# Four blocks of the V projection between the later S5 chunk states, and S5 scan steps in other places of VectorE's program

**Trace summary.** The page is one execution under the profiler, slowest core; times in us unless marked ns, Lnnn a source line. Parts: engine busy times, 40 slices in busy tenths (PEclk is TensorE's granted clock), DMA queues, the critical chain, the costliest instruction groups (busy, mean ns, idle before and its releaser), DMA issues.

```text
span 2056.2 us, 38117 instructions; the slowest of 8 cores (2044.1 to 2056.2 us)
## 1 busy us (share of the span) xinstructions
PE 1931.8 (94%) x13512; PEld 1064.9 (52%) x13512; DVE 1233.3 (60%) x2676; ACT 920.0 (45%) x1847; POOL 156.2 (8%) x203
## 2 busy tenths in 40 slices
PE   1687999999999999999999999998999999999996
PEld 0244445554555555555555545554555555555553
DVE  6876788962664475576462688884366324343447
ACT  3865743454466334334066574455437530302123
POOL 1001101001000011011000100100000000000000
PEclk9888999999999999999999999999999999999998
DMA  9744444317541566676446321201763132222104
GB/s 189 156 109 91 62 64 58 62 55 148 91 112 23 84 110 118 122 134 115 71 145 162 55 43 22 42 27 59 152 128 76 23 60 42 42 42 42 28 15 165
DMA packets 156458, 171.85 MB, mean 84 GB/s; under 512 B 7728, under 2 KB 151216, under 8 KB 156144
## 3 DMA queue, kind: packets, MB, share of 16 engines
q0 software_dynamic: 91728, 99.40, 31.2%
q1 hardware_dynamic: 33184, 51.76, 7.9%
q10 hardware_dynamic: 31360, 18.26, 3.4%
HBM read 225.32 MB, written 32.96 MB: 126 GB/s over the span
## 4 chain that ended last, share of the span: by engine, by line
PE 80%; DVE 8%; DMA 4%; issue 4%; ACT 2%; ACTq 0%; DVEq 0%; POOL 0%; POOLq 0%; SPq 0%
PE ps L346 57%; PE ps L347 8%; PE ps L494 6%; DVE sb_arena L1262 4%; PE ps L560 3%; PE ps L582 2%; PE ps L473 2%; DMA sb_wts<-w_in 2%; DMA sb_wts<-w_ada 1%; PE ps L368 1%; DVE sb_bB L1262 1%; DMA sb_x<-xT 1%; PE ps L357 1%; DVE sb_bB L1492 1%; DMA sb_arena<-Bic 1%
## 5 line engine op out<-in xcount | busy, mean ns | idle before, releaser
L346 PE MATMUL ps<-sb_hb,sb_wts 128*128 128x416 bf16 (+3 forms) x4480 | 902.8, 342 | 28.7 <-DVE sb_bA L1350 13.4
L346 PEld LDWEIGHTS ps<-sb_hb,sb_wts 128*128 128x128 bf16 x4480 | 431.9, 99 | 380.9 <-issue 48.5
L1324 DVE SCALAR_TENSOR_TENSOR sb_x<-ps,sb_mod,sb_x 128x416 f32<-128x416 f32 (+1 forms) x400 | 248.1, 641 | 163.8 <-PE ps L347 163.3
L346 PE MATMUL ps<-sb_bB,sb_wts 128*128 128x416 bf16 (+1 forms) x1680 | 332.3, 338 | 1.9 <-DVE sb_x L1324 1.9
L346 PE MATMUL ps<-sb_bA,sb_wts 128*128 128x416 bf16 (+1 forms) x1680 | 332.3, 338 | 1.3 <-ACT sb_bA L1148 1.3
L1034 ACT ACTIVATE sb_tb<-ps 128x416 bf16<-128x416 f32 (+1 forms) x320 | 157.5, 514 | 341.4 <-PE ps L347 317.3
L346 PEld LDWEIGHTS ps<-sb_bB,sb_wts 128*128 128x128 bf16 x1680 | 164.2, 98 | 130.6 <-issue 2.3
L346 PEld LDWEIGHTS ps<-sb_bA,sb_wts 128*128 128x128 bf16 x1680 | 163.8, 98 | 129.1 <-issue 1.5
L347 PE MATMUL ps<-sb_hb,sb_wts 128*128 128x416 bf16 (+3 forms) x640 | 218.1, 341 | 0.0
L999 ACT ACTIVATE sb_hb<-sb_x 128x416 bf16<-128x416 f32 (+1 forms) x200 | 96.1, 536 | 173.5 <-DVE sb_x L1324 153.9
L1262 DVE TENSOR_TENSOR sb_arena<-sb_arena,sb_s5c 128x1024 f32<-128x1024 f32 (+2 forms) x152 | 150.2, 997 | 14.7 <-DVE sb_arena L1262 0.5
(11 more groups left out here) (156 smaller groups left out, 1769.4 us busy)
## 6 DMA issues: line engine op xcount, KB each, us to landing
sb_wts<-w_ff POOLq DMA_DIRECT2D x64, 512.0 KB, 8.9
sb_wts<-w_ada POOLq DMA_DIRECT2D x48, 512.0 KB, 9.8
sb_wts<-w_in POOLq DMA_DIRECT2D x40, 512.0 KB, 10.2
sb_x<-xT SPq DMA_DIRECT2D x8, 1664.0 KB, 17.6
sb_wts<-tctab POOLq DMA_DIRECT2D x16, 640.0 KB, 4.3
xs<-sb_x SPq DMA_DIRECT2D x4, 1664.0 KB, 6.1
sb_x<-xs SPq DMA_DIRECT2D x4, 1664.0 KB, 20.3
yT<-sb_x SPq DMA_DIRECT2D x4, 1664.0 KB, 6.4
```

The lines of the kernel that those rows point to most:

```text
L346: h.matmul(bank[:, 0:tn], lhsT=wts[:, s, k, 128 * mm:128 * mm + 128], rhs=bufk(src, k, t0, tn), start=(k == 0), stop=False)
L1324: done(h.scalar_tensor_tensor(out=x[:, m, 0:hc], in0=p[:, 0:hc], scalar=mod[:, gate + m, 0:1], in1=x[:, m, 0:hc], op0=ALU.mult, op1=ALU.ad ...
```

**Old kernel.**

| | before |
|---|---|
| time, median of 3 runs | 2059.9 us |
| span of the profiled execution (slowest core) | 2056.2 us |
| TensorE busy | 1931.8 us, 94% |
| VectorE busy | 1233.3 us, 60% |
| ScalarE busy | 920.0 us, 45% |
| chain that ended last, by engine | TensorE 80%, VectorE 8%, DMA 4%, issue 4%, ScalarE 2% |
| TensorE busy in 1136.8 to 1157.8 us (chunk states, second layer) | 15.95 of 21.00 us |
| TensorE busy in 1157.8 to 1218.6 us (V, second layer) | 60.80 of 60.80 us |
| TensorE busy in 1408 to 1465 us (S5 output, second layer) | 53.21 of 57.00 us |

**Reference program.**

```python
pu, pv, ps, pga, pgb = split(h @ w_in)           # 1024 columns each
u = gelu(pu)
v = rmsnorm(gelu(pv), g_v)                       # needs the sum of squares of whole rows of V
mixed = causal_chunk_mix(v, w_spatial, b_spatial)  # 128x128 lower triangle per chunk and head group
y_a = u * mixed
y_b, h_last = s5_branch(ps, ...)                 # h_t = a_bar*h_{t-1} + b_bar*x_t, y = Re(C h) + D x, gelu, GLU
merged = sigmoid(pga) * y_a + sigmoid(pgb) * y_b
x = x + gt1 * (merged @ w_out)
x = x + gt2 * (square(relu(h2 @ w_ff1)) @ w_ff2)
```

**Modification.** TensorE does the first four of the 17 blocks of V's first half after chunks 3, 4, 5 and 6 of the chunk states, and ScalarE evaluates each behind the copies of its chunk; the squares of three of them follow at the start of V's own stage. VectorE masks the mixing matrices in `v_finish` instead of ahead of the scan, and makes one scan step in `v_finish` while ScalarE takes the root, one more ahead of U and four between U's halves. ScalarE copies running state `i` ahead of gate A's unit 3i+3 instead of 3i+9, and the rest in gate B accordingly, with none behind it.

```diff
+EARLY = (3, 4, 5, 6)
         def states(l):                       # TensorE
+            s = weights(("V", l, 0))
...
+                if k in EARLY:
+                    v_block(l, s, 0, EARLY.index(k))
...
+        def v_block(l, s, cb, i):
+            rows = 128 if i < 16 else 16
+            bank = banks.take(e, act_done, ("V", l, cb, i))
+            for k in range(8):
+                ins = h.matmul(bank[0:rows, :], lhsT=hb[:, k * NT + i * 128:k * NT + i * 128 + rows], rhs=wts[:, s, k, :],
+                               start=(k == 0), stop=(k == 7))
+            ins.then_inc(mm_done.sem, mm_done.one(("V", l, cb, i)))
+
         def v_half(l, cb):
             s = weights(("V", l, cb))
-            for i in range(17):
...
+            for i in range(0 if cb else len(EARLY), 17):
+                v_block(l, s, cb, i)
...
         # ScalarE, states(l): behind the copies of chunk k
+                if k in EARLY:
+                    v_gelu(l, 0, EARLY.index(k))
...
         # ScalarE, v_stage(l)
-            before = None
+            for i in range(len(EARLY) - 1):
+                v_square(l, 0, i)
+            before = (0, len(EARLY) - 1)
...
         def ga_stage(l):
-                if n >= 9 and n % 3 == 0:
-                    state_copy(l, n // 3 - 3)
+                if n >= 3 and n % 3 == 0:
+                    state_copy(l, n // 3 - 1)
...
         def gb_half(l, half):
-                if n % 2 and n + 20 * half < 39:
-                    state_copy(l, 11 + 10 * half + n // 2)
+                if n % 2 and (half == 0 or n > 1):
+                    state_copy(l, 13 + 9 * half + n // 2)
...
             kernel_evac(l, 1)
-            state_copy(l, 30)
-            state_copy(l, 31)
...
-        def v_finish(l):                     # VectorE
+        def v_finish(l, chain):
+            mask_matrices(l)
             e.wait_ge(act_done, act_done.at(("vq", l, 1, 16)))
...
+            advance(chain, 1)
             e.wait_ge(act_done, act_done.at(("vr", l)))
...
             sample_states(l)
-            mask_matrices(l)
             chain = scan(l)
             advance(chain, 33)
             mod_due()
             advance(chain, 33)
             mod_due()
-            v_finish(l)
+            v_finish(l, chain)
+            advance(chain, 1)
             u_half(l, 0, chain)
             mod_due()
+            advance(chain, 4)
             u_half(l, 1, chain)
```

More of the change, by code:

```diff
@@ L1049, in states, with v_gelu @@
                          ("Q", l, k, q))
+                if k in EARLY:
+                    v_gelu(l, 0, EARLY.index(k))
+        def v_gelu(l, cb, i):
+            e.wait_ge(mm_done, mm_done.at(("V", l, cb, i)))
+            p = pst_of["V", l, cb, i]
+            c = slice(512 * cb, 512 * cb + 512)
+            if i < 16:
+                if i == 8 and cb == 0:
+                    e.wait_ge(ss_st, ss_st.at(l))
+                done(h.activation(out=vtm[:, 1024 * i + 512 * cb:1024 * i + 512 * cb + 512], in_=p[:, :], func=AF.Gelu_apprx_tanh),
+                     ("vg", l, cb, i))
+            else:
+                e.wait_ge(dve_done, dve_done.at(("wc", l, 1, 8)))
+                for j in range(2):
+                    e.wait_ge(tab_st[j], tab_st[j].at(("tc", l)))
+                done(h.activation(out=vs32[:, c], in_=p[0:16, :], func=AF.Gelu_apprx_tanh), ("vg", l, cb, i))
+                done(h.activation(out=vs_bf[:, c], in_=p[0:16, :], func=AF.Gelu_apprx_tanh), ("vgb", l, cb))
+            act_done.now["V", l, cb, i] = act_done.n
         def v_square(l, cb, i):
@@ L1060, in v_stage @@
                 e.wait_ge(dve_done, dve_done.at(("wc", 0, 1, 8)))
-            before = None
+            for i in range(len(EARLY) - 1):
+                v_square(l, 0, i)
+            before = (0, len(EARLY) - 1)
             for cb in range(2):
[L1063 to L1080, removed]
+                for i in range(0 if cb else len(EARLY), 17):
+                    v_gelu(l, cb, i)
+                    v_square(l, *before)
                     before = (cb, i)
```

**Predicted.** The prediction took two nearly level paths, TensorE's matmuls and VectorE's scan, to bound the kernel around the change. It summed 5 us from the scan's end and 1 us kept of the chunk states to 2054 us, between 2043 and 2062.

**Effect.** New time over old: 1.0045, so close to no change.

The changed kernel is slower: it took 2067.7, 2068.6 and 2071.6 us, 1.0045 times the kernel before (95% interval 1.0031 to 1.0060), about 9 us. In some executions of either kernel one die runs at a lower clock; those are left out of every time and ratio here, and so the plain median of 2127.5 us is not the kernel's time. I had predicted 2054 us, with 2043 to 2062 as range.

What follows compares the result with a forecast made beforehand.

Steps and rivals of the forecast that it cites:

- let the issue catch up: Chunk states: four V blocks, 7.2 us per layer, fill TensorE's 11.7 us of stalls; V ends about 5 to 6 us earlier.
- take it back: U's first mix: reciprocal about 1 us later, TensorE there about 5 us earlier and waiting; at most 1 us per layer kept.
- the surer gain: Scan's end: six steps moved into VectorE's waits save 5.4 us per layer behind U, removing most of TensorE's 5.2 us wait.
- issue stalls that stay: Chunk states, slower case: scan starts 7.2 us later per layer, extra steps buy back about two thirds; about 2066 us.

**Why the prediction was wrong.**

The main cause of the outcome is VectorE's work ahead of gate A, the projection that follows U on TensorE. From the last chunk state to the end of U, VectorE's scan and TensorE's V and U run nearly level. The change shortened TensorE's path there and put six more scan steps (104 instead of 98) on VectorE's. The steps, with ScalarE's earlier copies of the running states but without any V block, made the time 1.0029 times that before (1.0020 to 1.0038), 6 of the 9 us. The V blocks alone came to 1.0011 (0.9995 to 1.0026), not clear of no change: their gain vanished in a wait of 11.5 us for VectorE. The two excesses add up to 0.0040 of the 0.0045 measured, within these intervals.

Point by point:

- That V blocks between the chunk states would let the issue catch up was right. The issue stalls fell from 11.7 to 5.7 us on the slowest cores, and V ended 6.6 and 5.3 us earlier in the two layers, where 5 to 6 was forecast.
- That U's first mix (TensorE's first product with the scaled mixing matrices) would take it back, because the reciprocal of V's norms stands behind 66 scan steps, was right in mechanism and too small. At most 1 us per layer was to be kept; 1.4 us was kept in the first layer and 2.0 us lost in the second. The reciprocal was to come about 1 us later; it came 0.7 us later in the first layer and 3.2 us in the second (medians over the cores). And the wait's second price was left out: TensorE stood still for 7.13 us, the granted clock fell from 1.00 to 0.50, and the next seven matmuls took 3.19 instead of 1.67 us.
- The step that failed is the one called the surer gain, 5 us of the 6 forecast: six scan steps moved into waits of VectorE would shorten the scan behind U by 5.4 us per layer, and remove most of the 5.2 us that TensorE waits in the S5 output, at the scan's end, for the diagonal kernels. Those waits did go, but U's last mix came 3.8 and 6.1 us later in the two layers, and from there to the S5 output's first state product, behind the wait that went, it took 127.7 / 127.2 us instead of 127.4 / 126.1. The gain at the scan's end was spent at gate A's start, where TensorE now waits 2.53 us for U's last gelu in the second layer, and seven matmuls of 416 columns take 2.58 us before and behind that wait, against 1.39 us further on. In the kernel before, gate A starts there without a wait and at 1.39 us.
- Why the steps did not fit into the waits: VectorE's waits (1.69 us for the root, and others around U's halves) were taken as room that could be filled while the rest of U kept its place. In U the two engines have the same pace: in the kernel before TensorE's units start 1.95 us apart (at 1225.69, 1227.64 and 1229.59 us), and VectorE's mixed units with their scan steps 1.90 us ((1235.77 - 1230.07) / 3). So what VectorE does late at the boundary between U's halves stays late to the end. The steps that the six pushed into U's last units are also not the short ones. There the scan carries its state over its eight lanes, in chains of small operations. VectorE's timeline of the changed kernel, second layer, around U's end:

```profile
1302.35 0.74 DVE L1505 SCALAR_TENSOR_TENSOR sb_bB<-ps,sb_vec_sb,sb_bias_b 128x512 bf16<-128x512 f32 x1
1303.01 0.15 DVE L1273 TENSOR_TENSOR sb_bB<-sb_bB,sb_tb 128x16 bf16<-128x16 bf16 x1
1303.27 0.45 DVE L1273 TENSOR_TENSOR sb_arena<-sb_arena,sb_s5c 128x64 f32<-128x64 f32 x2
1303.82 0.28 DVE L1273 TENSOR_TENSOR sb_arena<-sb_arena 128x64 f32<-128x64 f32 x1
1304.20 3.27 DVE L1440 COPY sb_arena<-sb_arena 128x64 f32<-128x64 f32 x1
1307.58 0.34 DVE L1273 TENSOR_TENSOR sb_arena<-sb_arena 128x32 f32<-128x32 f32 x2
```

  GpSimd, which clears the mixing matrices' tile as soon as U's last mix is done:

```profile
1303.88 3.51 POOL L1745 MEMSET sb_aux<- 128x4096 bf16 x1 [38.52 <-PE ps L517]
```

  TensorE in the same stretch:

```profile
1301.57 0.16 PE L517 MATMUL ps<-sb_WI,sb_arena 16*128 16x16 bf16 x1 [2.07 <-ACT sb_tb L1118]
...
1303.59 0.17 PE L517 MATMUL ps<-sb_WI,sb_arena 16*128 16x16 bf16 x1 [1.51 <-ACT sb_tb L1118]
1303.82 2.58 PE L347 MATMUL ps<-sb_hb,sb_wts 128*128 128x416 bf16 x7
...
1309.28 2.58 PE L347 MATMUL ps<-sb_hb,sb_wts 128*128 128x416 bf16 x7 [2.53 <-ACT sb_tb L1118]
```

  Two carry steps stand ahead of the sample mixes for which TensorE waits 2.07 and 1.51 us. The next one takes from 1303.27 to 1307.83 us, most of it in one copy that lasts 3.27 us, where it usually takes 0.23, and ends with GpSimd's clearing; ScalarE's gelu (idle for 5.09 us) and gate A's second unit queue behind it. Before, a copy was held in the same way (2.20 us), but TensorE was already in gate A and waited for nothing. In the first layer the clearing starts only after TensorE's wait at gate A (1.41 us), so that wait is not GpSimd's doing. With the four steps between U's halves made behind U, the time fell to 1.0011 (0.9997 to 1.0024).
- The strongest case that I named for a slower time, issue stalls that stay, did not happen; the time ended on that side for another reason. That the 2066 us given for it lie near the measured time is chance, and its own terms, 7.2 us lost and 5.4 won back in each of two layers, make 2063.5.

That the change was in the right place, and only its balance was off, is shown by the kernel with six of the 66 steps taken from ahead of the reciprocal and ScalarE's copies back in their old places: 0.9938 (0.9918 to 0.9957), 13 us faster than before. The longest wait at the first mix fell from 7.13 to 1.34 us. Without the V blocks the same order gave 0.9996 (0.9986 to 1.0006). The Trainium skill, page Perfetto Trace Analysis, section Optimization Strategies, says that when the matmul engine idles for others, the engines that block the critical path are the ones to optimize. In the changed kernel TensorE waited, by way of ScalarE, for VectorE, and there the runs agree: with six steps less on VectorE's path the time went from 1.0045 to 0.9938. In the kernel before, without the V blocks, the same relief brought nothing (0.9996).

Not separated: how much of the 6 us of the steps and copies without V blocks is the plain length of six steps, how much the copy held by GpSimd at U's end, and how much ScalarE's earlier copies of the running states, which moved along with the steps. The copies can have no part in what was lost ahead of the last mix (3.5 and 0.8 of the 4.2 and 2.4 us lost behind V in the two layers), since the first of them that moved stands in gate A.

**What to carry to other kernels.**

When two engines run level through several stages, a stall filled on one is worth only what the other can follow: find what the next common point waits for (here the reciprocal, behind 66 scan steps), and take as much off that path as was filled. An engine's small waits inside a stage where both keep the same pace are not free room, since what is put there shifts all that follows. Count a new wait of TensorE with the slower matmuls behind it as well. Where a VectorE operation takes far over its usual time without a recorded wait, lay GpSimd's timeline beside it: here a clearing of 3.5 us held a copy of 0.23 us.

**What the runs showed of the hardware.**

The clock, on the slowest cores in the second layer: after a wait of 7.13 us TensorE's granted clock was 0.50 for the next units, and seven matmuls of 512 columns took 3.19 us instead of 1.67; behind the 1.34 us wait the same group took 1.67 us.

One VectorE copy of 128x64 fp32 numbers, six times in each layer, took 0.23 us in the median and about 3 us once or twice. The line's view (duration ns min/median/max), before and after:

```profile
L1429 DVE COPY sb_arena<-sb_arena x12: 224/226/3037, 323.5 to 1306.2; 128x64 f32<-128x64 f32 x12
```

```profile
L1440 DVE COPY sb_arena<-sb_arena x12: 225/226/3282, 319.2 to 1310.2; 128x64 f32<-128x64 f32 x12
```

The timelines show what held it: GpSimd was clearing a tile. Before, in the second layer, the same happened to a copy of the same shape on another line:

```profile
1289.85 3.51 POOL L1731 MEMSET sb_aux<- 128x4096 bf16 x1 [36.93 <-PE ps L510]
```

```profile
1291.24 2.20 DVE L1417 COPY sb_arena<-sb_arena 128x64 f32<-128x64 f32 x1
```

In each of the eight profiled kernels, on every core and in both layers (128 cases), one such copy starts 0.32 to 1.40 us into that MEMSET and ends 0.07 to 0.09 us after it, whichever copy of the scan it is. A TENSOR_TENSOR of VectorE under the same MEMSET, at 1289.99 us, took its usual 0.41 us. No run moved the MEMSET.

For TensorE's issue stalls, which stood in a stretch with a DMA share of 1.16, the profile names no engine. But in the kernel before, all 29 stalls of 0.9 us or more in the chunk states, over the eight cores, ended 2.2 to 3.0 us after a packet of one queue that the profile marks as instruction (q8, on the slowest core 112 packets and 1.84 MB in the whole run); on that core these packets come 4 to 8 us apart in that stage. The Trainium skill, page Runtime: NRT & Kernel Launch, section Instruction fetch mechanics, says that an engine's instruction memory is refilled by DMA in blocks, at a cost that is mostly hidden. The packets fit such blocks; if the stalls are waits for them, the cost was not hidden here, with 11.7 us on the slowest core. That a refill is what the stalls waited for was not tried.
